# One token order, channel-major conv partitions, single-transfer hops, a sigmoid gate and bf16 weight copies in a two-layer hybrid trunk

**Profiler page.** The page is one execution under the profiler, slowest core; times in us unless marked ns, Lnnn a source line. Parts: engine busy times, 40 slices in busy tenths (PEclk is TensorE's granted clock), DMA queues, the critical chain, the costliest instruction groups (busy, mean ns, idle before and its releaser), DMA issues.

```text
span 2938.7 us, 38193 instructions; the slowest of 8 cores (2915.1 to 2938.7 us)
## 1 busy us (share of the span) xinstructions
PE 2715.9 (92%) x12909; PEld 1288.7 (44%) x13156; DVE 1474.9 (50%) x2156; ACT 892.0 (30%) x1441; POOL 162.6 (6%) x193
## 2 busy tenths in 40 slices
PE   4799997899989999899998999989998899998998
PEld 1444444344444444444444444444444444454443
DVE  3654356643745435553465544554454644555444
ACT  2341133412443113431245222252232521244113
POOL 1000000000001000000000000000000000000000
PEclk8899998999999999999999999999999999999999
DMA  8686506854568561685458644476546845338521
GB/s 142 140 117 85 77 10 142 145 87 72 145 157 126 76 86 58 115 144 79 73 190 154 98 69 69 104 119 110 78 119 176 130 72 86 72 81 135 78 37 58
DMA packets 277307, 302.01 MB, mean 103 GB/s; under 512 B 18816, under 2 KB 246272, under 8 KB 272896
## 3 DMA queue, kind: packets, MB, share of 16 engines
q0 software_dynamic: 189280, 184.56, 43.5%
q1 hardware_dynamic: 87840, 114.99, 13.1%
HBM read 442.12 MB, written 41.94 MB: 165 GB/s over the span
## 4 chain that ended last, share of the span: by engine, by line
PE 79%; DVE 7%; DMA 5%; ACT 4%; issue 4%; SPq 2%; DVEq 0%; ACTq 0%
PE ps L408 29%; PE ps L396 28%; PE ps L377 7%; PE ps L334 5%; PE ps L302 3%; DVE H L761 2%; PE ps L313 2%; PE ps L269 2%; DMA MIX<-gad 2%; PE ps L289 2%; DMA GP<-spd 1%; PE ps L282 1%; DVE F L917 1%; DVE MIX L781 1%; DVE W L801 1%
## 5 line engine op out<-in xcount | busy, mean ns | idle before, releaser
L396 PE MATMUL ps<-H,W 128*128 128x512 bf16 x4024 | 889.4, 379 | 10.8 <-DVE H L761 7.0
L408 PE MATMUL ps<-F,W 128*128 128x512 bf16 x3997 | 887.9, 379 | 10.3 <-DVE F L917 5.1
L396 PEld LDWEIGHTS ps<-H,W 128*128 128x128 bf16 x4096 | 400.5, 98 | 491.8 <-issue 10.7
L408 PEld LDWEIGHTS ps<-F,W 128*128 128x128 bf16 x4096 | 399.9, 98 | 490.8 <-issue 11.1
L927 DVE TENSOR_TENSOR X<-ps,X 128x512 f32<-128x512 f32 x512 | 355.5, 694 | 470.1 <-PE ps L408 470.0
L646 ACT ACTIVATE SIG<-ps 128x512 f32<-128x512 f32 x256 | 152.8, 597 | 849.4 <-PE ps L396 847.2
L917 DVE TENSOR_TENSOR F<-ps,SIG 128x512 bf16<-128x512 f32 x256 | 177.0, 692 | 248.3 <-ACT SIG L646 247.5
L917 DVE TENSOR_TENSOR F<-ps,RT 128x512 bf16<-128x512 f32 x256 | 177.4, 693 | 218.6 <-ACT RT L646 218.6
L377 PE MATMUL ps<-MIX,W 128*128 128x512 bf16 x1024 | 243.6, 401 | 41.8 <-DVE SQ L891 35.4
L646 ACT ACTIVATE RT<-ps 128x512 f32<-128x512 f32 x256 | 152.8, 597 | 283.2 <-PE ps L396 277.0
L761 DVE SCALAR_TENSOR_TENSOR H<-X,PV,NSD 128x512 bf16<-128x512 f32 x208 | 195.3, 980 | 53.4 <-ACT NSD L558 45.7
(11 more groups left out here) (88 smaller groups left out, 1509.5 us busy)
## 6 DMA issues: line engine op xcount, KB each, us to landing
W<-w_ff POOLq DMA_DIRECT2D x128, 1024.0 KB, 11.3
W<-w_in POOLq DMA_DIRECT2D x30, 1024.0 KB, 9.1
W<-tapd SPq DMA_DIRECT2D x24, 1024.0 KB, 5.4
X<-xT SPq DMA_DIRECT2D x64, 256.0 KB, 7.0
W<-w_out POOLq DMA_DIRECT2D x16, 1024.0 KB, 17.3
outT<-X SPq DMA_DIRECT2D x16, 1024.0 KB, 5.1
MIX<-xT SPq DMA_DIRECT2D x48, 256.0 KB, 5.2
spd<-MIX SPq DMA_DIRECT2D x32, 256.0 KB, 5.4
```

Of the source, the lines that this page charges most:

```text
L396: mm = pe.matmul(bank(b), lhsT=W[:, s, dc, (hc % 4) * 128:(hc % 4 + 1) * 128], rhs=H[:, dc, tsl(tt)], start=(dc == 0), stop=(dc == 7))
L408: mm = pe.matmul(bank(b), lhsT=W[:, s, hc, (dco % 4) * 128:(dco % 4 + 1) * 128], rhs=Fb[:, tt, hc, :], start=(hc == 0), stop=(hc == 7))
```

**Timings so far.**

| | us |
|---|---|
| median of 3 runs (2941.2 to 3058.51) | 2944.07 |
| the profiled execution's own time | 2939.78 |
| its span, slowest core (others from 2915.1) | 2938.7 |
| TensorE busy (92%) | 2715.9 |
| VectorE busy (50%) | 1474.9 |
| ScalarE busy (30%) | 892.0 |
| GpSimd busy (6%) | 162.6 |
| mean busy time of one 128x512 matmul, MLP (L396, 889.4 / 4024) | 0.221 |
| the same, W_out (L377, 243.6 / 1024) | 0.238 |
| the same, first projection (L282, 131.7 / 496) | 0.266 |
| TensorE waiting for GP<-spd / for MIX<-gad | 28.7 / 6.3 |

**Reference program.**

```python
# x (8, 4096, 1024) f32; DEPTH 2; CHUNK 128; 4 + 4 groups of 128 channels; CONV_W 31; D_FF 4096
for l in range(DEPTH):
    h = rms_norm(x, norm1_g[l])
    u_a, v_a, val_b, gate_b = split(h @ w_in[l])            # 512 columns each
    u, v = gelu(u_a), layer_norm(gelu(v_a))
    a_out = u * (tril(w_s[l][head]) @ v + b_s)               # within chunks of 128 positions
    g = val_b * sigmoid(gate_b)
    c = causal_depthwise_conv1d(g, conv_w[l], width=31) + conv_b
    b_out = silu(group_layer_norm(c))                        # over the 128 channels of a group
    x = x + concat([a_out, b_out]) @ w_out[l]
    x = x + square(relu(rms_norm(x, norm2_g[l]) @ w_ff1[l])) @ w_ff2[l]
return rms_norm(x, final_g)
```

**Patch.** Tokens are put in one order on the host, phases within chunks of 128 tokens (before: phases within 512 for x, natural order inside H, U and V), so H is written contiguously; the reordering into MIX's phase-major layout is done by the gate, the sgu product and W_out's addition in runs of 32. Conv partitions become channel-major (4c + j instead of 32j + c), so each hop to or from HBM is one transfer instead of four. The gate is `sigmoid` times value (before: tanh + 1, with 0.5 in the taps). In the first two layer passes SyncE stores every loaded weight slot as bf16 in HBM (wbd), and later passes load those copies. The 4-block constants are made from one matmul with SEL; the mask of the sgu weights is applied in four parts. conv_var(1) and ln_pair(1) with silu 2 and 3 are moved ahead of u matmuls and u_gelus.

```diff
     # layouts
-    spd = nc.dram_tensor("spd", [4, 128, TB], BF16, kind="Internal").ap()
-    gad = nc.dram_tensor("gad", [4, 128, TB], BF16, kind="Internal").ap()
+    spd = nc.dram_tensor("spd", [4, PH, 128, NM], BF16, kind="Internal").ap()
+    gad = nc.dram_tensor("gad", [4, PH, 128, NM], BF16, kind="Internal").ap()
+    wbd = nc.dram_tensor("wbd", [LI, NFILL, 128, 4096], BF16, kind="Internal").ap()
-    def byphase(ap):
-        return ap.rearrange("p (m j) -> p j m", j=PH)
+    def chunks(ap):
+        return ap.rearrange("p (c j m) -> p c j m", c=4, j=PH)
+    def phases(ap):
+        return ap.rearrange("p j (c m) -> p c j m", c=4)
...
     # TensorE
+        on.wait_ge("sel")
+        claim(0, "jones")
+        pe.matmul(bank(0)[:, 0:128], lhsT=SEL[:], rhs=SEL[:], start=True, stop=True).then_inc(*C.tick("selmm"))
...
             v_mm(i, 6)
             v_mm(i, 7)
             u_mm(i, 0, 0)
+            conv_var(i, 1)
             u_mm(i, 1, 0)
-            conv_var(i, 1)
             u_mm(i, 2, 0)
             u_mm(i, 3, 0)
...
     # ScalarE
-            act.activation(out=SIG[:, gi % 2, :], in_=..., func=AF.Tanh, scale=0.5)
+            act.activation(out=SIG[:, gi % 2, :], in_=..., func=AF.Sigmoid)
...
             v_gelu(i, 6)
             v_gelu(i, 7)
-            for cc in range(4):
-                u_gelu(i, cc, 0)
+            u_gelu(i, 0, 0)
             ln_pair(i, 1)
             silu(i, 2)
             silu(i, 3)
+            for cc in range(1, 4):
+                u_gelu(i, cc, 0)
             for cc in range(4):
                 u_gelu(i, cc, 1)
...
     # VectorE: norm_h, gate, taps, sgu, wout_add
-            if n == "n1":
-                ho = byphase(ho)
-                xa, ns = (t.rearrange("p (j m) -> p j m", j=PH) for t in (xa, ns))
...
-            dve.scalar_tensor_tensor(out=mixv(4 + gi, tt), in0=byphase(SIG[:, gi % 2, :]), scalar=1.0,
-                                     in1=byphase(bank(...)), op0=ALU.add, op1=ALU.mult)
+            dve.tensor_tensor(out=phases(mixv(4 + gi, tt)), in0=chunks(SIG[:, gi % 2, :]),
+                              in1=chunks(bank(...)), op=ALU.mult)
...
-            dve.tensor_tensor(out=out, in0=TAPS[:, lg * 4 + a, 0:32].unsqueeze(2).to_broadcast([128, 32, 32]),
-                              in1=MASK[:].unsqueeze(1).to_broadcast([128, 32, 32]),
+            dve.tensor_tensor(out=out, in0=TAPS[:, lg * 4 + a, 0:32].rearrange("p (q s) -> p q s", s=PH).unsqueeze(2)
+                              .to_broadcast([128, 8, 32, PH]),
+                              in1=MASK[:].unsqueeze(1).unsqueeze(3).to_broadcast([128, 8, 32, PH]),
...
-            dve.tensor_tensor(out=mixv(h, cg), in0=byphase(tmp), in1=byphase(U[:, h, tsl(cg)]), op=ALU.mult)
+            dve.tensor_tensor(out=phases(mixv(h, cg)), in0=chunks(tmp), in1=chunks(U[:, h, tsl(cg)]), op=ALU.mult)
...
-            dve.tensor_tensor(out=xs(dco, tt), in0=bank(...), in1=xs(dco, tt), op=ALU.add)
+            dve.tensor_tensor(out=chunks(xs(dco, tt)), in1=chunks(xs(dco, tt)),
+                              in0=bank(...).rearrange("p (j c m) -> p c j m", j=PH, c=4), op=ALU.add)
...
     # GpSimd: mask of the sgu weights; weight loads
-            gp.affine_select(out=WM[:], in_=PT[:, T_WS:T_WS + 1024].rearrange("p (a t) -> p a t", a=8),
-                             pattern=[[0, 8], [1, 128]], ...).then_inc(*C.tick("wm"))
+            for j in range(PH):
+                rows = slice(32 * j, 32 * j + 32)
+                if j:
+                    on.wait_ge("wmq", j - 1)
+                w = gp.affine_select(out=WM[rows]..., in_=PT[rows, T_WS:T_WS + 1024]..., ...)
+                w.then_inc(*(C.tick("wmq", j) if j < PH - 1 else C.tick("wm")))
...
                 before = slot_before(i, *fill)
                 if before is not None:
                     on.wait_ge(*before)
+                n = i * NFILL + FILL_NO[fill] - SLOTS
+                if 0 <= n < LI * NFILL and FILLS[n % NFILL][0] != "tap":
+                    on.wait_ge("ws%d" % s, n)
+                if i >= LI:
+                    on.wait_ge("ws%d" % slot_of(l, *fill), l * NFILL + FILL_NO[fill])
+                    gp.dma_start(out=tapflat(s), in_=wbd[l, FILL_NO[fill]]).then_inc(*C.dma("w%d" % s, i, fill))
+                    continue
                 gp.dma_start(out=W[:, s, :, :], in_=src).then_inc(*C.dma("w%d" % s, i, fill))
...
     # SyncE: hops, copies
-            src = spd[gi].rearrange("(a c) (j m) -> j c a m", a=PH, j=PH)
-            for j in range(PH):
-                sp.dma_start(out=GP[32 * j:32 * j + 32, gi, :, HALO:HALO + NM],
-                             in_=src[j]).then_inc(*C.dma("spread%d" % gi, i))
+            sp.dma_start(out=GP[:, gi, :, HALO:HALO + NM],
+                         in_=spd[gi].rearrange("a p m -> p a m")).then_inc(*C.dma("spread%d" % gi, i))
...
-            src = gad[gi].rearrange("(j c) (a m) -> a c j m", j=PH, a=PH)
-            for a in range(PH):
-                sp.dma_start(out=MIX[32 * a:32 * a + 32, 4 + gi, :].rearrange("p (j m) -> p j m", j=PH),
-                             in_=src[a]).then_inc(*C.dma("gather%d" % gi, i))
+            sp.dma_start(out=MIX[:, 4 + gi, :],
+                         in_=gad[gi].rearrange("a (c j) m -> (a c) (j m)", j=PH)).then_inc(*C.dma("gather%d" % gi, i))
+        def keep(i, *fill):
+            n, s = i * NFILL + FILL_NO[fill], slot_of(i, *fill)
+            ...
+            sp.dma_start(out=wbd[i, FILL_NO[fill]], in_=tapflat(s)).then_inc(*C.dma("ws%d" % s, n))
...
+            if i < LI:
+                for cg in (2, 3, 1, 0):
+                    keep(i, "wi", cg)
             gather_out(i, 0)
             ...
             gather_in(i, 3)
+            if i < LI:
+                keep(i, "wo", 0)
+                keep(i, "wo", 1)
+                for q in range(4):
+                    for k in range(2):
+                        keep(i, "w1", q, k)
+                    for k in range(2):
+                        keep(i, "w2", q, k)
+                    if q == 0 and more:
+                        for dc in range(8):
+                            x_ahead(i + 1, 0, dc)
```

More of the change, by code:

```diff
@@ L156, in build_once @@
     ONESB = sb("ONESB", [128, 128], BF16)
+    SEL = sb("SEL", [128, 128], BF16)
     ONESJ = sb("ONESJ", [128, 128], BF16)
@@ L429, in tensor_program @@
                 on.wait_ge("cbs")
+                on.wait_ge("njf")
                 claim(5, "cbc")
@@ L572, in tanh @@
                 on.wait_ge("glu", i, *((tt, gi - 2) if gi >= 2 else (0, gi + 2)))
-            act.activation(out=SIG[:, gi % 2, :], in_=bank(proj_banks.get((i, tt, gi), (0, 0))[1]), func=AF.Tanh,
-                           scale=0.5).then_inc(*C.tick("tanh", i, tt, gi))
+            act.activation(out=SIG[:, gi % 2, :], in_=bank(proj_banks.get((i, tt, gi), (0, 0))[1]), func=AF.Sigmoid
+                           ).then_inc(*C.tick("tanh", i, tt, gi))
         def v_gelu(i, tc):
@@ L780, in gate @@
                 on.wait_ge("wout", i - 1, 1, 7)
-            dve.scalar_tensor_tensor(out=mixv(4 + gi, tt), in0=byphase(SIG[:, gi % 2, :]), scalar=1.0,
-                                     in1=byphase(bank(proj_banks.get((i, tt, gi), (0, 0))[0])), op0=ALU.add,
-                                     op1=ALU.mult).then_inc(*C.tick("glu", i, tt, gi))
+            dve.tensor_tensor(out=phases(mixv(4 + gi, tt)), in0=chunks(SIG[:, gi % 2, :]),
+                              in1=chunks(bank(proj_banks.get((i, tt, gi), (0, 0))[0])), op=ALU.mult).then_inc(*C.tick("glu", i, tt, gi))
         def taps(i, k):
@@ L790, in taps @@
                 on.wait_ge("tapcast")
-                dve.tensor_tensor(out=TP8[:, lg:lg + 4, :].rearrange("p g (s c) -> p g s c", c=32),
-                                  in0=TAPS[:, lg:lg + 4, 32:36].unsqueeze(3).to_broadcast([128, 4, 4, 32]),
-                                  in1=MASK[:].unsqueeze(1).unsqueeze(1).to_broadcast([128, 4, 4, 32]),
+                dve.tensor_tensor(out=TP8[:, lg:lg + 4, :].rearrange("p g (c s) -> p g c s", c=32),
+                                  in0=TAPS[:, lg:lg + 4, 32:36].unsqueeze(2).to_broadcast([128, 4, 32, 4]),
+                                  in1=MASK[:].unsqueeze(1).unsqueeze(3).to_broadcast([128, 4, 32, 4]),
                                   op=ALU.mult).then_inc(*C.tick("tap8", i, gi))
@@ L798, in taps @@
                 on.wait_ge(*before)
+                n = i * NFILL + FILL_NO[("tap", gi)] - SLOTS
+                on.wait_ge("ws%d" % slot_of(i, "tap", gi), n)
             lg = l * 4 + gi
-            out = tapflat(slot_of(i, "tap", gi))[:, a * 1024:(a + 1) * 1024].rearrange("p (s c) -> p s c", c=32)
-            dve.tensor_tensor(out=out, in0=TAPS[:, lg * 4 + a, 0:32].unsqueeze(2).to_broadcast([128, 32, 32]),
-                              in1=MASK[:].unsqueeze(1).to_broadcast([128, 32, 32]),
+            out = tapflat(slot_of(i, "tap", gi))[:, a * 1024:(a + 1) * 1024].rearrange("p (q c s) -> p q c s", c=32, s=PH)
```

(92 more changed lines are left out.)

**Forecast.** TensorE, busy 92% of the span, was taken to bound the kernel, so gains come from waits around the mixer. 12 + 20 + 30 + 16 - 6 - 3 = 69 us; 2944 - 69 = 2875 us, range 2838 to 2922.

**Effect.** The edit saved 1.1% of the run time.

The changed kernel takes 0.9887 of the time of the kernel before (95% interval 0.9847 to 0.9927): about 33 us of 2944, where 69 us were forecast. Its profiled execution took 2903.46 us, with spans of 2885.5 to 2902.4 us on the 8 cores. (Ratios leave out the executions in which one die of four cores ran slower and at a lower granted clock; the plain medians, 3029.35 us before and 2916.2 us after, contain them.) The time of about 2911 us lies inside the forecast range of 2838 to 2922 us, but the gain is less than half of the forecast. The metric follows the slowest of 8 cores, so the mean of the 8 spans of a profiled execution is given too: 2928.1 us before, 2893.5 us after.

A forecast was written before the change was run, and what follows sets the result against it.

The forecast's parts named there:

- the reorder: Sgu stage: conv_var and ln_pair(1) earlier end waits, late u_gelus add 34 us; net gain about 30 us.
- The second normalisation comes 4 us sooner, and the waits for RT and SQ and the small waits for gathers mostly end: Sgu stage: normalisation some 4 us sooner; 17.4 us behind RT, 35.4 us behind SQ and small MIX gather waits mostly end.
- The late u_gelus hold the fourth sgu matmul 4.3 us a pass, 34 us: Sgu stage: three u_gelus behind the silus hold banks, delaying the fourth sgu matmul about 4.3 us in 8 layers, 34 us.
- The norm that writes H costs 0.74 instead of 1.36 us, 12 us of waits go: Norm writing H: contiguous, about 0.74 us instead of 1357 ns; about 12 of TensorE's 27.2 us waiting for H go.
- One transfer per hop takes 20 of 28.7 us of waiting for GP: Conv hops: one transfer instead of four, behind a cheaper gate, takes 20 of the 28.7 us of waiting for GP.
- Fewer waits give 16 us of clock back: Matmuls after waits, as in W_out, run at half rate; fewer and shorter waits give back some 16 us over the layers.
- The mask in four parts makes ADD 6 us later: Ahead of the 16.9 us wait for ADD: the four-part mask selection costs about 6 us more.
- Copies cost 3 us in the first passes and bring nothing: First two layers: 44 MB of weight copies compete with spreads and gathers, about 3 us; bf16 reloads count for nothing.

**Why the prediction had the direction right and the size wrong.**

The forecast was 69 us of gain, to 2875 us; the gain was 33 us. The main cause of the difference is one step: the reorder of ScalarE's and TensorE's work around the second half of the conv was forecast to save a net 30 us and costs about 34 us. With both orders put back the kernel took 2866 to 2876 us, 0.9727 of the kernel before, and the mean of its 8 cores' spans ("mean core" below) was 34.1 us shorter than with the whole change. The rest of the change is what brings the gain, and alone it brings about twice as much: 68.7 us (2928.1 to 2859.4 us of mean core) against 34.6 with the reorder. The terms forecast for that rest add up to 12 + 20 + 16 - 6 - 3 = 39 us. So a second error, 30 us too little for the rest, made up for nearly half of the first, 64 us too much for the reorder. That was luck: with the rest at 39 us the gain would have been about 5 us.

- "The second normalisation comes 4 us sooner, and the waits for RT and SQ and the small waits for gathers mostly end": partly. It did come sooner, 5.7 us behind the first u matmul of pass 3 instead of 10.1. The 17.4 us wait for RT and the sgu matmuls' waits for SQ ended, but W_out's wait for SQ only went from 35.4 to 25.7 us, and most of that came from the faster product and not from the order: with the order put back it was 29.5. It is a wait for VectorE's work behind the last sgu matmuls, which the earlier normalisation doesn't remove. The net of 30 us implies 64 us of saved waits; those that the step names hold only 17.4 + 35.4 + 6.3 = 59.1, and the reorder saved 30.7 on the slowest cores, 26.4 on average.
- "The late u_gelus hold the fourth sgu matmul 4.3 us a pass, 34 us": the right wait on the right bank, but it is 6.5 us a pass, 52.4 us. Before the first late gelu ScalarE waited 1.4 us for VectorE's normalised tile, then loaded its table (1.28 us), did eight silus (4 us) and loaded the gelu table again (1.28 us). The size of the wait is where this term was off, by 18 us. With another turn of the PSUM banks, in which the bank of a late gelu is claimed later, this wait fell to 36.8 us and moved to the u matmuls. The Trainium skill gives the load of a table as about 1283 ns ("ScalarE: Activation LUTs", "What ACT_TABLE_LOAD costs"); the rows here show 1.28 us.
- Not counted for the reorder: what follows the new wait. The 32 u matmuls behind it ran at a mean granted clock of 0.77 where with the order put back they ran at 0.89 (8 passes, 8 cores), 9.2 us over the span; and the matmuls of conv_var (moved ahead too) now wait 0.7 us a pass for the squares. With only the gelus put back the mean core was 24.9 us faster; with conv_var put back as well, 9.2 us more.
- "The norm that writes H costs 0.74 instead of 1.36 us, 12 us of waits go": right, and somewhat more. The op takes 743 ns and the wait fell from 27.2 to 10.5 us; with the stride alone put back 12.4 us of it and 19.7 us of mean core came back.
- "One transfer per hop takes 20 of 28.7 us of waiting for GP": too much. The slowest core's wait fell by only 6.4 us, to 22.3, since one 13.6 us wait struck it. Over all cores it fell by 12.2 us, from 24.8 to 12.6; with four transfers alone put back it was 27.4.
- "Fewer waits give 16 us of clock back": about right. On the cores with every record of a group the matmuls of W_out were busy 231.5 us instead of 243.1, the two groups of the first projection 250.2 instead of 262.3 and the conv's 136.9 instead of 142.6, but the u matmuls 131.5 instead of 122.6: 20 us net. (The 0.266 us for one matmul of the first projection before the change divides by 496 records where 512 matmuls ran; on complete traces it is 0.259, and 0.247 after.)
- "The mask in four parts makes ADD 6 us later": wrong in its path. The mask took 5.5 instead of 1.8 us, but it was ready at 41.1 us, and the matmuls that read it ran at 70.1 us. The wait for ADD, which ends at 87.3 us, is for the tap matrices that VectorE builds ahead of ADD, and it fell from 16.9 to 15.8 us. A small wait of 2.3 us for the first weights came instead.
- "Copies cost 3 us in the first passes and bring nothing": wrong in sign, small in size. Without them the mean core was 6.8 us slower. They do cost 3.3 us in the first projection of pass 2, but give back 10 us in conv and v of pass 1 (43.9 us without them, 33.9 with), where they hold back the loads of W_out's weights until the hops into GP are through. That they hold back the loads is in the traces; that this alone is the gain was not tried.

The clock is read from rows. In the kernel before, W_out began behind a 4.4 us wait with a granted clock of 0.52 over the next 4.35 us and 1.00 after it:

```profile
1243.65:1248.00 4.35, 4.35 (x11) 1.60 (x12) 1.86 (x3) 0.00 (x0) 0.00 (x0) 0.52 1.12 179
1248.00:1276.00 28.00, 26.66 (x124) 11.98 (x123) 14.24 (x23) 11.09 (x17) 0.88 (x1) 1.00 1.13 159
```

(Columns as for every stretch: us from the start, length, busy time of TensorE, weight loads, VectorE, ScalarE, GpSimd, granted clock, DMA share, GB/s.) There a 512-column matmul came every 0.43 us, the 1.2 GHz level, and every 0.22 us after, the 2.4 GHz level. The Trainium skill ("TensorE: Matmul & The Clock Gate", "Wait — 56ns, not 53.3ns?") gives 426.7 and 215.7 ns; the trace agrees with both.

The gain of the rest, 2928.1 to 2859.4 us of mean core, is made up of about 20 us (contiguous H), 11 to 18 us (one transfer per hop) and 7 us (copies), each measured by putting that part alone back in the whole change. The remaining 24 to 31 us were not isolated. By stage, on the mean of the 8 cores and with the order put back, 12.1 us of the gain stand in u and sgu and 8.4 in W_out, stages that moved by at most 1.6 us when one of the three parts was put back. The traces name candidates: the product into MIX at 426 instead of 692 ns, the gate at 687 instead of 1063 ns, and the wait for gathers, 6.3 us on the slowest core before (2.4 on average) and absent after.

**What to carry to other kernels.**

When work is moved ahead on one in-order engine, price what it is moved in front of: here three gelus that together take 1.6 us held banks of PSUM, and behind silus and two table loads they held TensorE for 6.5 us in every pass. Walk the claims of each bank through the new order, with the table loads in it, and count the slower matmuls behind each new wait. Test a bundle of changes part by part: a bundle that brings 1% here held a part that cost as much.

**What the runs showed of the hardware.**

- A wait made shorter need not bring a milder restart: when TensorE's wait in the sgu stage was cut from 6.6 to 4.6 us, the granted clock over the 8.4 us behind it stayed at 0.716 on average (64 cases each, 0.64 to 0.84). The next wait, 3.2 us in front of W_out in both kernels, was then followed by a lower clock, 0.79 on average instead of 0.88. 15.6 us of waits taken away brought 4.7 us.
- Writing bf16 with a step of 4 elements made a 512-element op on VectorE take 1357 to 1360 ns instead of 743; runs of 32 elements read from PSUM cost the W_out addition nothing (688 ns, 685 before).
- With one transfer per hop, the hop into GP at the start of a block holds TensorE for 12.8 and 13.6 us on two cores and for at most 6.6 us on the six others that run the same program; the slowest core of 8 sets the time, so its price is more than its mean.
- Two loads of 1 MB, issued by GpSimd while 256 KB hops run on SyncE's queue, went with hops that took 11.5 us to land instead of 5.6, and with a stage 10 us longer. So loads that no engine waits for may still cost time.
